# One 8 KB block of SBUF moved from the row gathers to the table stream

**Profile.** The page is one execution under the profiler, slowest core; times in us unless marked ns, Lnnn a source line. Parts: engine busy times, 40 slices in busy tenths (PEclk is TensorE's granted clock), DMA queues, the critical chain, the costliest instruction groups (busy, mean ns, idle before and its releaser), DMA issues.

```text
span 3748.5 us, 30238 instructions
## 1 busy us (share of the span) xinstructions
PE 3282.9 (88%) x11390; PEld 2132.4 (57%) x11390; DVE 2441.7 (65%) x3688; ACT 368.1 (10%) x817; POOL 1341.7 (36%) x1003
## 2 busy tenths in 40 slices
PE   3798888899988789499999999999799998989980
PEld 3743333376654688356888888888444443434430
DVE  5537999935761349868998754444655655656669
ACT  0112222202221100201000000000000000000000
POOL 0004666601000013212228888887322323333333
PEclk9899989996559999799999999999899999999995
DMA  9632222248635778677999999999999999999995
GB/s 283 217 115 89 68 67 90 68 135 275 219 103 179 265 268 305 238 260 306 399 420 378 383 379 375 383 373 364 415 419 416 419 416 417 420 417 419 419 419 225
DMA packets 377937, 1108.41 MB, mean 296 GB/s; under 512 B 62865, under 2 KB 264129, under 8 KB 272449
## 3 DMA queue, kind: packets, MB, share of 16 engines
q0 software_dynamic: 119872, 574.80, 39.7%
q1 hardware_dynamic: 257920, 531.68, 39.1%
HBM read 1068.48 MB, written 37.93 MB: 295 GB/s over the span
## 4 chain that ended last, share of the span: by engine, by line
DMA 28%; POOL 13%; PE 12%; DVE 10%; issue 4%; ACT 0%; DVEq 0%; PEldq 0%; POOLq 0%
DMA resid<-in_expert_v,picks 13%; DMA region_b<-in_expert_v,picks 11%; POOL gmat L1415 9%; PE ps L1251 6%; PE ps L1278 5%; DMA region_b<-in_expert_u,picks 3%; POOL region_b L1408 3%; DVE region_b L1599 3%; DVE area L1616 2%; DMA wring<-in_w_qp 1%; POOL wring L1408 1%; DVE small L1476 1%; POOL resid L1408 1%; PE ps L1235 0%; DMA resid<-in_expert_u,picks 0%
## 5 line engine op out<-in xcount | busy, mean ns | idle before, releaser
L1300 PE MATMUL ps<-area,wring 128*128 128x256 f32 x4096 | 884.3, 380 | 0.6 <-ACT resid L1351 0.6
L1300 PEld LDWEIGHTS ps<-area,wring 128*128 128x128 f32 x4096 | 780.3, 191 | 104.4 <-ACT resid L1351 0.8
L1616 DVE SCALAR_TENSOR_TENSOR area<-region_b,small,area 128x2048 f32<-128x2048 f32 x167 | 392.4, 2351 | 263.3 <-DMA region_b<-in_expert_v,picks 259.6
L1599 DVE CUSTOM_DVE_ANT_0 region_b<-region_b,ps 128x2048 f32<-128x2048 f32 x171 | 386.8, 2286 | 230.5 <-DMA region_b<-in_expert_u,picks 229.5
L1408 POOL DMA_INDIRECT region_b<-in_expert_u,picks x211 | 239.6, 1136 | 830.5 <-DVE hidden L1599 444.8
L1312 PE MATMUL ps<-wring 128*128 128x512 f32 x1024 | 452.9, 605 | 58.7 <-DVE wring L1647 50.2
L1312 PE MATMUL ps<-wring,area 128*128 128x512 f32 x1024 | 446.1, 599 | 26.9 <-DVE area L1647 26.9
L1415 POOL DMA_INDIRECT gmat<-small,picks x256 | 403.5, 1576 | 78.1 <-issue 77.8
L1408 POOL DMA_INDIRECT region_b<-in_expert_v,picks x169 | 221.3, 1309 | 485.7 <-DVE area L1616 426.9
L1312 PEld LDWEIGHTS ps<-wring 128*128 128x128 f32 x1024 | 198.8, 195 | 312.4 <-issue 275.4
L1312 PEld LDWEIGHTS ps<-wring,area 128*128 128x128 f32 x1024 | 196.7, 193 | 276.1 <-issue 245.1
(11 more groups left out here) (278 smaller groups left out, 3428.5 us busy)
## 6 DMA issues: line engine op xcount, KB each, us to landing
wring<-in_expert_ut SPq DMA_DIRECT2D x128, 1024.0 KB, 8.6
wring<-in_expert_v SPq DMA_DIRECT2D x128, 1024.0 KB, 9.1
wring<-in_w_ada SPq DMA_DIRECT2D x48, 2048.0 KB, 9.4
wring<-in_w_in SPq DMA_DIRECT2D x16, 2048.0 KB, 9.2
wring<-in_w_out SPq DMA_DIRECT2D x16, 2048.0 KB, 9.2
wring<-in_w_qp SPq DMA_DIRECT2D x16, 2048.0 KB, 15.3
gmat<-zero POOLq DMA_DIRECT2D x16, 1024.0 KB, 16.2
resid<-in_x SPq DMA_DIRECT2D x8, 1024.0 KB, 12.3
```

The lines of the kernel that those rows point to most:

```text
L1300: mm = pe.matmul(ps[:, 4 + a % 4, 0:DT], w[:, k, :], h2T_rest[:, k, P:3 * P], start=(k == 0), stop=(k == KD - 1))
L1599: dve.tensor_tensor_reduce(gather_buf[b], gather_buf[b], h2[t] if r < FROM_PSUM else h2_psum, 1.0, 0.0, ALU.mult, ALU.add, hiddens[t][:, s ...
L1616: ins = dve.scalar_tensor_tensor(a, gather_buf[b], coef[:, s:s + 1], a, ALU.mult, ALU.add)
```

**Starting point.**

- median of 3 runs: 3753.16 us (3751.63 to 3754.7)
- the profiled execution: 3750.67 us, span 3748.5 us
- TensorE busy: 3282.9 us (88%)
- VectorE busy: 2441.7 us (65%)
- GpSimd busy: 1341.7 us (36%)
- moved by DMA: 1108.41 MB, mean 296 GB/s

**Task.**

```python
def chunk(args):
    tc, ec, gc = args
    u = expert_u[ec]
    v = expert_v[ec]
    act = jax.nn.gelu(jnp.einsum('td,thkd->thk', tc, u,
                                 preferred_element_type=jnp.float32), approximate=False)
    return jnp.einsum('thk,thkd->td', gc * act, v.astype(jnp.float32))
```

**Modification.** The second half of one ring slot, ring_b[1], until now the rows' fifth buffer, becomes the stream's fourth. The rows keep four buffers and get a fifth (a block of resid, formerly the sixth) from item 172 on.

```diff
-        stream = [ring_a[0], ring_a[1], ring_b[0]]
+        stream = [ring_a[0], ring_a[1], ring_b[0], ring_b[1]]
         NSTREAM = len(stream)
-        gather_buf = [region_b[:, D * n:D * (n + 1)] for n in range(NB)] + [ring_b[1], resid[:, 3, :]]
+        gather_buf = [region_b[:, D * n:D * (n + 1)] for n in range(NB)] + [resid[:, 3, :]]
...
-        FIFTH, SIXTH = 90, 172
+        FIFTH = 172
         buffer, before, uses, held = [], [], [], {}
         for r in range(ITEMS):
-            free = [b for b in range(NB + (r >= FIFTH) + (r >= SIXTH)) if not (X_AT[0] < r < STORE0 + 8 and held.get(b) == X_AT[0])]
+            free = [b for b in range(NB + (r >= FIFTH)) if not (X_AT[0] < r < STORE0 + 8 and held.get(b) == X_AT[0])]
...
-            row_in = [sem6(f"row_in{b}") for b in range(NB + 2)]
+            row_in = [sem6(f"row_in{b}") for b in range(NB + 1)]
...
                         elif b == NB:
-                            pool.wait_ge(panel_used, first["end"] - 1)
-                        elif b == NB + 1:
                             pool.wait_ge(picked, 4 * PH)
```

**Effect.** Change in run time: +0.25%.

The changed kernel takes 3763.85 us (median of 20 runs, 3756.95 to 3777.99) against 3755.91 us (20 runs, 3750.45 to 3761.8) before: ratio 1.0025, 95% interval 1.0016 to 1.0034. It is some 8 to 9 us slower, small but beyond the noise. The profiled execution took 3769.55 us, span 3767.4 us. It is one of the longer of the 20, and the profiled execution of the kernel before (3750.67 us) is a short one, so the two traces show the loss about twice as large as the medians do (18.9 us of span).

What follows compares the result with a forecast made beforehand. From 1800 us the kernel was taken to be bound by its transfers. The sum was 3753 - 0 (stream) + 2 (rows before row 172) + 1 (tail) = 3756 us, 8 times in 10 between 3746 and 3772.

Steps and rivals of the forecast that it cites:

- The step that failed first: Rows between row 90 and row 172: VectorE's product rate with four buffers equals that with five, so 0 to 5 us.
- the 2 us in the sum: The amount added to the forecast for the rows having one buffer less between row 90 and row 172.
- the 0 to 5: The range, in us, put on the rows falling behind with one buffer less between row 90 and row 172.
- The rival: Before row 172, VectorE waits 2.5 us for the fifth row in 16 rounds; with tail, 3799 us; over 0.2% slower: 0.27.
- the tail: After the last stream tile, rows issued every 2.48 us; five buffers give 12.4 us a trip; 1 us, at worst 6.
- The second step that failed: From 1800 us on, DMA share 1.00 to 1.06: the change only alters whose requests queue, bytes stay the same.
- The stream's fourth buffer: Stream tiles from 1800 us: little use for another buffer, only 8.3 us of waits; gain at most 8 us, expected 0.

Runs made afterwards that it cites:

- the second measurement: The changed kernel measured once more without an edit, on another chip beside 31 runs of the kernel before: 3761.69 us, ratio 1.0017.

**Why the prediction was right in its range and wrong about two steps.**

The forecast was 3756 us, no change that matters, between 3746 and 3772. The kernel took 3763.85 us, inside the range, but slower by 0.25%, which had a chance of 0.27. The forecast was a change of 3 us on a median of three runs, 3753 us; the change measured was 7.9 us by the medians, on 3755.91 us. That the time fell inside the range is in part luck: two steps behind it were wrong, and the loss they left out, 11 to 24 us by item 190 in single traces, came to 8 us at the end.

**The main cause.** While VectorE chooses experts it works in rounds: a choice of about 9.5 us, then five row products of 2.2 us. With five row buffers the fifth row is asked for before the choice, some 18 us before it is needed. With four, it is asked for only when the first product has freed a block, and lands 7 to 12 us later; VectorE has 6.6 us of work left and then waits. In the six rounds from item 90 to 119 its waits for rows rose from 4.6 to 14.8 us in the profiled execution (9.9 us in a second one), and where a round began, with its four rows landed and no block free, the rate of the DMA fell in single slices of 3.3 us from some 420 GB/s to between 159 and 350. Giving back a fifth buffer for items 90 to 171 alone brought the kernel to 3755.4 us, ratio 1.0000 (0.9992 to 1.0009), with the rest of the change in place; taking a second one away there cost 47 us (1.0118). The Trainium skill, Perfetto Trace Analysis, Optimization Strategy, reads the same gap, repeated over a stretch of the kernel on the engine that should be saturated, as a possible sign of too few buffers; this trace agrees, with a wait of mostly 1 to 3 us before the last product of each of the six rounds.

**The step that failed first: the rate with four buffers equals that with five.** The prediction compared VectorE's product time in four windows of 50 us of the kernel before (26.49 us in the first, taken for four buffers, a mean of 25.7 in the others with five) and put 0 to 5 us on the stretch. The first window was misread: the fifth block was filled for the first time at 1833 us, in the middle of it, and not at 1870. And such a window holds about two rounds, and one product more or less is 2.3 us of it, while the effect is (14.8 - 4.6) / 6 = 1.7 us a round: the windows could not show it. Before 1800 us four buffers cost next to nothing, but the DMA was not full there: at 322 GB/s a gather landed in 8.3 us (median, 1700 to 1800 us) and three rounds (items 60 to 74) took 65.2 us, as long as with five buffers behind item 90 (64.5 and 65.1). With four buffers behind item 90, at 392 GB/s, a gather took 12.0 us and three rounds 69.9 and 70.2. Items 90 to 190 took 471 to 473 us in three traces with five buffers and 484 to 497 us in four with four, 11 to 24 us more than in the kernel before. Of the whole kernel that is less: 5.1 us (1.0010, by its interval 0.4 to 7 us) with four buffers there as the only change, and 6.3 to 8.5 us given back by the fifth (3755.4 against 3761.69 and 3763.85). So the 2 us in the sum were too few, and the 0 to 5 about right or slightly too low, but not for the reason given.

**The rival had the mechanism and too high a price.** It was the fifth row, found missing after a choice, at 2.5 us in each of 16 rounds, and 6 us in the tail: 3799 us. There are 14 such rounds, as VectorE's last choice stands before item 155 and ends at 2157 us, not at 2240. Measured on VectorE's waits, it was 1.7 us a round in the first six, and in the eight behind them (items 120 to 159) 36.8 us of waits against 27.7, 1.1 us a round; at items 160 to 171, without a choice, it was nothing (35.7 against 36.9). Behind item 121 GpSimd, which issues two scatters beside each gather, is busy 164 of 200 us (2000 to 2200 us) and hardly waits for a free buffer in the kernel before (0.9 us into region_b from 1985 to 2238 us, 11.6 after), so it is probably the pace there, and a late block costs less. Items 172 to 190 took 6 us longer too (94.5 against 88.3), and 3 us longer with four buffers only up to item 171 and six behind; no run says why. Behind item 190 part came back: items 190 to 255 took 323.3 us against 329.6.

**The second step that failed: a full DMA share means that nothing can be lost.** The share was 1.00 and 1.03 in the two windows from 1800 to 2000 us, and the prediction took the requests in the queue to be interchangeable. It fell to 0.99 and 0.98, and the rate from 408 to 392 GB/s over those 200 us (to 400 in a second trace): 3.2 MB, 7.7 us at the 417 GB/s of the later part. The stream could not fill the gap, since TensorE, busy 100 of 100 us, takes its tiles at its own pace. And as the later part runs at 413 to 417 GB/s in every trace, what is missing is not made up: the profiled execution had moved 8.2 MB less by 3600 us, worth 19.7 us, and was 18.9 us longer.

**The stream's fourth buffer, expected to give 0, at most 8 us: inside that bound, and perhaps more than 0.** The wait for stream tiles in the second pass fell from 8.3 to 1.6 us, but that for weighed pieces rose from 77 to 94 us, as the pieces hang on the rows. With the moved block left idle, and so three stream buffers, the kernel took 3766.62 us against 3761.69 for the changed kernel on the same chip (1.0018 to 1.0038 and 1.0008 to 1.0026). With a fifth row buffer from item 90 on and no sixth, three stream buffers gave 1.0007 and four 1.0000. Both pairs point to a gain of 3 to 5 us; in each the intervals overlap, so it is likely but not shown.

**The tail, expected to cost 1 us and at worst 6: no cost seen in it.** With five buffers GpSimd still issued a row every 2.48 us. Never having a sixth row buffer, with all else as before, gave 1.0007 (0.9998 to 1.0016), 3.1 us by the medians, which is not told from nothing.

What stays open is how the small rest is shared. Four buffers at items 90 to 171 alone gave 1.0010 (1.0001 to 1.0019), less than the whole change (1.0025, and 1.0017 in the second measurement), though the intervals overlap. By the medians on one chip the parts would add up: 5.1 us for the early stretch and 3.1 for the missing sixth buffer make 8.2, where both together, with the block idle, measured 10.9, and the stream's fourth buffer takes 3 to 5 off. So that the kernel with the fifth buffer given back lost nothing need not mean that the sixth is worth nothing; only the early stretch is shown to cost.

**What to carry to other kernels.**

When an engine alternates between another task and a burst of n buffered items, count buffers against the burst, not against the mean rate: n buffers hide the fetches behind the task, and with n - 1 the last fetch starts only when the first buffer is free. What that costs hangs on the trip: a gather of 8.3 us hardly exceeded the 6.6 us of work left here, one of 12.0 us did. Judge it from the timeline of single rounds, since a window that holds two of them hides 2 us in each, and take from the timeline, too, when a buffer first comes into use. And beside a DMA that looks saturated ask which stream can use the bandwidth if another pauses; here the other one's consumer was busy all the time, so the bytes were lost, and they were paid at the end.

**What the runs showed that I had not expected.**

The loss went further than from VectorE to the rows. Late choices also delay the gates, for whose exponentials ScalarE waits in program order ahead of the next activations of the first pass. In the changed kernel that wait was 30.4 us at its longest, and TensorE, never idle from 1800 us until then, stood 6.6 us; with three row buffers at items 90 to 171 it was 47.2 us, and TensorE stood 23.4 us at once and 9.4 more. With four buffers there and the block idle it was 24.5 and 0.7 us, with four there as the only change 26.6 and 2.8. Each time TensorE's stand is the wait less 23.8 us; the kernel lets it run four stream tiles ahead of ScalarE, which fits. In the second trace of the changed kernel the wait was 21.2 us and TensorE did not stand at all, and in the kernel before, behind 1853 us, it was 7.1 us. So this second loss sets in only above a bound, and it may be why the changed kernel's times scatter more (21 us between lowest and highest of 20, against 11); that is not shown.

The fewer gathers were under way, and the less the DMA moved, the sooner one landed: the median of 1 MB gathers from 1853 to 1985 us was 14.7 us with five row buffers and 12.0 with four, and 8.3 us from 1700 to 1800 us at 322 GB/s. By the Trainium skill, DMA: Bandwidth & Descriptors, Anatomy of one DMA, a transfer that GpSimd issues costs some 2.0 us and its bytes at 436 GB/s, which gives an estimate of 4.4 us for this size. No run here has a gather alone, so that the rest is time in the queue is likely but not shown.

The DMA share does not tell the rate: it stood at 1.05 with 376 GB/s while the gates were scattered (2000 to 2600 us), and at 1.02 with 417 GB/s behind it.
